# Gate logits of a hybrid encoder layer in seven-product units instead of eight-product tiles

## What was changed

Tiles 0 and 1 of each branch's gate logits are computed as before. The other six tiles of each branch are taken two at a time, which gives nine units a layer; each is seven products of four blocks (12 matmuls each) over quarters C11, C12, C21, C22 of two tiles by two halves. VectorE makes the weight sums, GpSimd their remainders. The block sums of the activations are made beside the plain tiles. The branch products of a unit's first tile stand after its P3, those of the second after P6 of the next unit. The merged tiles are kept in full and rounded at the end, and the first four groups of W_out take blocks 0 to 5 first. The loops over tiles are written out. The core of the diff (TensorE, then ScalarE, VectorE and GpSimd; constants ahead):

```diff
+PLAIN_M = 2
+GATE_U = 3 * (KD - PLAIN_M) // 2
+PLAIN_PAIRS = MIX_PROJ + 2 * PLAIN_M
+MIX_PAIRS = PLAIN_PAIRS + KD // 2
+MIX_GROUPS = 4 * MIX_PROJ + 12 * PLAIN_M + 2 * KD
+BRANCH_K = ((0, 2), (2, 6), (6, 8))
+BRANCH_BANKS = (4, 6, 7)
+QUARTERS = (("C11", 0, 0), ("C21", 0, 1), ("C12", 1, 0), ("C22", 1, 1))
...
+            def gates(l, g_end):
+
+                def product(what, u, lhs, b, begin, ready=None):
+                    slot, k0 = {"P1": (0, 0), "P2": (0, QK), "P6": (1, 0), "P5": (1, QK), "P7": (2, 0), "P4": (2, QK),
+                                "P3": (3, 0)}[what]
+                    for k in range(QK):
+                        if ready:
+                            ready(k)
+                        wh, wl = (w_tile(part, slot, k0 + k) for part in range(2))
+                        pe.matmul(bank(b), wh, lhs(0, k), start=begin and k == 0, stop=False, skip_group_check=True)
+                        pe.matmul(bank(b), wh, lhs(1, k), start=False, stop=False, skip_group_check=True)
+                        mm = pe.matmul(bank(b), wl, lhs(0, k), start=False, stop=k == QK - 1, skip_group_check=True)
+                    mm.then_inc(gu_prod, 1)
+
+                def branch(u, s):
+
+                    a, z = BRANCH_K[u % 3]
+                    pe.wait_ge(br_split, branch_no(l, u, s))
+                    for hf in range(2):
+                        r = 4 * u + 2 * s + hf
+                        if r >= 3:
+                            pe.wait_ge(br_out, 4 * GATE_U * l + r - 2)
+                        b = BRANCH_BANKS[r % 3]
+                        for k in range(a, z):
+                            wh, wl = (w_tile(part, 3, QK + branch_at(u, s)[0] + k - a) for part in range(2))
+                            pe.matmul(bank(b), wh, br_op(0, k, hf), start=k == a, stop=False)
+                            pe.matmul(bank(b), wh, br_op(1, k, hf), start=False, stop=False)
+                            mm = pe.matmul(bank(b), wl, br_op(0, k, hf), start=False, stop=k == z - 1)
+                        mm.then_inc(br_done, 1)
...
+                for u in range(GATE_U):
+                    at, a, d = GATE_U * l + u, BANK_A[u % 2], BANK_D[u % 2]
+                    first = u == 0
+                    pe.wait_ge(gu_w0_lo, at + 1)
+                    if u >= 2:
+                        pe.wait_ge(gu_c21_out, at - 1)
+                    else:
+                        pe.wait_ge(evac, g_end + (4 if u else 1))
+                    product("P1", u, lambda part, k: x_op(part, k, 0), a, True)
+                    if not first:
+                        pe.wait_ge(gu_c11_out, at)
+                    product("P2", u, lambda part, k: x_op(part, QK + k, 0), BANK_E, True)
+                    pe.wait_ge(gu_lo, low_gate("T2", l, u))
+                    pe.wait_ge(gu_snap1, at + 1)
+                    product("P6", u, lambda part, k: s_op(1, part, k), a, False, made(1) if first else None)
+                    if not first:
+                        branch(u - 1, 1)
+                    pe.wait_ge(gu_lo, low_gate("T1", l, u))
+                    if u >= 2:
+                        pe.wait_ge(gu_c12_out, at - 1)
+                    else:
+                        pe.wait_ge(evac, g_end + 4)
+                    product("P5", u, lambda part, k: s_op(0, part, k), d, True, made(0) if first else None)
+                    pe.wait_ge(gu_lo, low_gate("T3", l, u))
+                    pe.wait_ge(gu_snap2, at + 1)
+                    product("P7", u, lambda part, k: x_op(part, k, 1), a, False, s3_made if first else None)
+                    pe.wait_ge(gu_lo, low_gate("T4", l, u))
+                    pe.wait_ge(gu_snap3, at + 1)
+                    product("P4", u, lambda part, k: x_op(part, QK + k, 1), a, False)
+                    pe.wait_ge(gu_lo, low_gate("B22", l, u))
+                    pe.wait_ge(gu_c22_out, at + 1)
+                    product("P3", u, lambda part, k: s_op(2, part, k), d, False, made(2) if first else None)
+                    branch(u, 0)
+                branch(GATE_U - 1, 1)
...
-                for q in range(4):
-                    if q % 2 == 0:
-                        pe.wait_ge(mg_ready, 2 * KD * l + 2 * KD - 1 + q // 2)
-                    group(tile_of(po, q % 2), q % 2, go + q, q, mg_op, K8, q // 2)
-                pair_groups(po + 1, po + 1, go + 4, mg_op)
+                gates(l, g + 4 * MIX_PROJ + 12 * PLAIN_M)
+                po, go = PLAIN_PAIRS, g + 4 * MIX_PROJ + 12 * PLAIN_M
+
+                pe.wait_ge(gu_c21_out, GATE_U * (l + 1))
+                pe.wait_ge(gu_c12_out, GATE_U * (l + 1))
+                for ks in (range(6), range(6, KD)):
+                    for q in range(4):
+                        pe.wait_ge(w_split, tile_of(po, q % 2))
+                        for k in ks:
+                            pe.wait_ge(mg_ready, 2 * KD * l + MG_ORDER.index((k, q // 2)) + 1)
+                            wh, wl = (w_tile(part, q % 2, k) for part in range(2))
+                            pe.matmul(bank(q), wh, x_op(0, k, q // 2), start=k == 0, stop=False, skip_group_check=True)
+                            pe.matmul(bank(q), wh, x_op(1, k, q // 2), start=False, stop=False, skip_group_check=True)
+                            mm = pe.matmul(bank(q), wl, x_op(0, k, q // 2), start=False, stop=k == KD - 1, skip_group_check=True)
+                        if ks[-1] == KD - 1:
+                            mm.then_inc(group_done, 1)
+                pair_groups(po + 1, po + 1, go + 4, x_op)
...
+                def snap(u, what, into, b, old, done):
+                    products(what, u)
+                    if old:
+                        act.wait_ge(*old)
+                    copy(into, bank(b)).then_inc(done, 1)
+
+                def sigmoid(u, quarter, sem_, v):
+                    second = quarter in ("C12", "C22")
+                    act.wait_ge(sem_, v)
+                    alone(act)
+                    act.activation(gate_at(u, quarter), gate_at(u, quarter), ACT.Sigmoid,
+                                   bias=pcol(l, PC_BG + u % 3 * KD + gate_tile(u, second))).then_inc(gu_sig, 1)
...
+                def branch_high(u, s):
+                    act.wait_ge(br_in[s], branch_in(l, u, s))
+                    copy(branch_cols(0, u, s), branch_raw(u, s)).then_inc(br_hi_made, 1)
...
+                for u in range(GATE_U):
+                    at, a = GATE_U * l + u, BANK_A[u % 2]
+                    final = u == GATE_U - 1
+                    if u:
+                        sigmoid(u - 1, "C12", gu_scaled, scaled_no(u - 1, 3))
+                    snap(u, "P1", s1[u % 2][:, :], a, (gu_c11_out, at - 1) if u >= 2 else None, gu_snap1)
+                    sigmoid(u, "C11", gu_scaled, scaled_no(u, 1))
+                    if u:
+                        branch_high(u - 1, 1)
+                    snap(u, "P6", u2[u % 2][:, :], a, (gu_c12_out, at - 1) if u >= 2 else None, gu_snap2)
+                    if final:
+                        merged_high(range(0, 2))
+                        pair_high(PLAIN_PAIRS, 0, None)
+                        merged_high(range(2, 4))
+                        products("P5", u)
+                        pair_high(PLAIN_PAIRS, 1, None)
+                        merged_high(range(4, 6))
+                    else:
+                        w0_high(u + 1)
+                        t_high("T1", u + 1, "P5")
+                        t_high("T2", u + 1, "P6")
+                    snap(u, "P7", u3[:, :], a, (gu_c22_out, at) if u else None, gu_snap3)
+                    if not final:
+                        t_high("T3", u + 1, "P7")
+                    sigmoid(u, "C22", gu_scaled, scaled_no(u, 2))
+                    if final:
+                        merged_high(range(6, 8))
+                        branch_high(u, 0)
+                        branch_high(u, 1)
+                        merged_high(range(8, 10))
+                        products("P4", u)
+                        merged_high(range(10, 12))
+                    else:
+                        t_high("T4", u + 1, "P4")
+                        branch_high(u, 0)
+                    sigmoid(u, "C21", gu_c21_out, at + 1)
+                    if not final:
+                        b22_high(u + 1)
+                sigmoid(GATE_U - 1, "C12", gu_scaled, scaled_no(GATE_U - 1, 3))
+                merged_high(range(12, 16))
...
+                def quarter12(u):
+                    products("P3", u)
+                    dve.tensor_tensor(gate_at(u, "C12"), bank(BANK_D[u % 2]), u2[u % 2][:, :], ALU.add).then_inc(gu_c12_out, 1)
+
+                def scale12(u):
+                    scale_own(u, "C12", 0, (gu_c12_out, GATE_U * l + u + 1))
+
+                def branch_low(u, s):
+                    dve.wait_ge(br_hi_made, branch_no(l, u, s))
+                    dve.tensor_tensor(branch_cols(1, u, s), branch_raw(u, s), f32(branch_cols(0, u, s)),
+                                      ALU.subtract).then_inc(br_split, 1)
...
```

(178 more changed lines are left out.)

221 lines of the change are left out of this document (187 added, 34 removed).

## The computation

```python
proj = u @ w_in                                  # the last 3*1024 columns are the gate logits gl
...
gates = jax.nn.sigmoid(gl.reshape(bsz, n, N_BRANCH, D_MODEL) + b_gate.reshape(N_BRANCH, D_MODEL))
a0, a1 = POOL_WIDTH, POOL_WIDTH + ATT_WIDTH      # 256, 768
merged = (gates[:, :, 0] * (y_pool @ w_branch[:a0])
          + gates[:, :, 1] * (y_att @ w_branch[a0:a1])
          + gates[:, :, 2] * (y_conv @ w_branch[a1:]))
return merged @ w_out, ...
```

## Baseline

| | |
|---|---|
| time, median of 3 (lowest, highest) | 2654.51 us (2653.41, 2654.93) |
| time of the profiled execution | 2655.74 us |
| its span | 2653.9 us |
| TensorE matmuls | 17936, busy 2632.4 us (99%) |
| VectorE busy | 1705.1 us (64%) |
| ScalarE busy | 1073.1 us (40%) |
| GpSimd busy | 901.3 us (34%) |
| DMA | 210.44 MB, mean 79 GB/s |
| granted TensorE clock | 0.998 |

### One profiled run, no edit

The page is one execution under the profiler, slowest core; times in us unless marked ns, Lnnn a source line. Parts: engine busy times, 40 slices in busy tenths (PEclk is TensorE's granted clock), DMA queues, the critical chain, the costliest instruction groups (busy, mean ns, idle before and its releaser), DMA issues.

```text
span 2653.9 us, 52846 instructions
## 1 busy us (share of the span) xinstructions
PE 2632.4 (99%) x17936; PEld 2592.2 (98%) x17936; DVE 1705.1 (64%) x2592; ACT 1073.1 (40%) x1938; POOL 901.3 (34%) x730
## 2 busy tenths in 40 slices
PE   9999999999999999999999999999999999999998
PEld 8999999989999999999999999998999999999998
DVE  7888824664454888882488886266554457988623
ACT  5444513333333544452344444143333344444412
POOL 4655203140001565530256651043100035666112
PEclk9999999999999999999999999999999999999999
DMA  4232323212222222323222232231222222322321
GB/s 131 72 93 81 88 77 90 85 48 73 78 74 82 62 73 81 92 75 87 84 72 80 79 94 85 69 109 54 65 71 71 81 79 58 87 79 87 88 73 62
DMA packets 431022, 210.44 MB, mean 79 GB/s; under 512 B 44777, under 2 KB 429259, under 8 KB 430859
## 3 DMA queue, kind: packets, MB, share of 16 engines
q1 hardware_dynamic: 427252, 205.17, 27.0%
q10 hardware_dynamic: 3638, 3.51, 0.4%
HBM read 205.12 MB, written 5.29 MB: 79 GB/s over the span
## 4 chain that ended last, share of the span: by engine, by line
PE 92%; DVE 6%; ACT 1%; issue 1%; POOL 1%; DVEq 0%; ACTq 0%; POOLq 0%
PE ps L755 11%; PE ps L757 11%; PE ps L756 11%; PE ps L661 9%; PE ps L663 9%; PE ps L662 9%; PE ps L860 7%; PE ps L861 7%; PE ps L862 7%; PE ps L691 5%; PE ps L743 4%; DVE mid_lo L2022 2%; PE ps L1010 1%; PE ps L988 1%; PE ps L891 1%
## 5 line engine op out<-in xcount | busy, mean ns | idle before, releaser
L2447 POOL TENSOR_TENSOR w_lo<-raw,w_hi 128x512 fp32r<-128x512 f32 x288 | 426.5, 1491 | 362.9 <-ACT w_hi L1193 361.2
L755 PE MATMUL ps<-x_r,w_hi 128*128 128x320 f32 x1728 | 534.2, 309 | 0.0
L757 PE MATMUL ps<-x_r,w_lo 128*128 128x320 f32 x1728 | 534.0, 309 | 0.0
L1761 DVE TENSOR_TENSOR w_lo<-raw,w_hi 128x1024 fp32r<-128x1024 f32 (+1 forms) x236 | 289.8, 1232 | 340.7 <-ACT w_hi L1201 340.6
L2398 POOL TENSOR_TENSOR acc_y<-acc_y,sq 128x320 f32<-128x320 f32 x95 | 95.3, 1003 | 1086.8 <-ACT sq L1211 1083.4
L756 PE MATMUL ps<-x_r,w_hi 128*128 128x320 f32 x1440 | 445.0, 309 | 0.0
L1201 ACT ACTIVATE w_hi<-raw 128x1024 fp32r<-128x1024 f32 (+1 forms) x244 | 248.9, 1026 | 470.7 <-PE ps L862 293.9
L860 PE MATMUL ps<-mid_hi,w_hi 128*128 128x320 f32 x1392 | 433.6, 311 | 5.1 <-DVE mid_lo L2022 4.5
L861 PE MATMUL ps<-mid_lo,w_hi 128*128 128x320 f32 x1392 | 430.2, 309 | 0.0
L862 PE MATMUL ps<-mid_hi,w_lo 128*128 128x320 f32 x1392 | 430.1, 309 | 0.0
L661 PE MATMUL ps<-x_r,w_hi 128*128 128x320 f32 x1088 | 345.3, 317 | 0.0
(11 more groups left out here) (235 smaller groups left out, 5093.0 us busy)
## 6 DMA issues: line engine op xcount, KB each, us to landing
raw<-in_ffn_w_gate_dram SPq DMA_DIRECT2D x352, 128.0 KB, 2.3
raw<-in_ffn_w_up_dram SPq DMA_DIRECT2D x352, 128.0 KB, 2.3
raw<-in_ffn_w_down_dram SPq DMA_DIRECT2D x348, 128.0 KB, 2.2
raw<-in_w_in_dram SPq DMA_DIRECT2D x304, 128.0 KB, 2.3
raw<-in_w_branch_dram SPq DMA_DIRECT2D x64, 128.0 KB, 2.6
raw<-in_w_out_dram SPq DMA_DIRECT2D x64, 128.0 KB, 2.3
raw<-in_ffn_w_down_dram SPq DMA_DIRECT2D x68, 64.0 KB, 1.9
rows<-in_x_prompt_dram SPq DMA_DIRECT2D x4, 512.0 KB, 6.0
```

What stands on the lines that cost most here:

```text
L755: pe.matmul(bank(b), wh, lhs(0, k), start=begin and k == 0, stop=False, skip_group_check=True)
L757: mm = pe.matmul(bank(b), wl, lhs(0, k), start=False, stop=k == QK - 1, skip_group_check=True)
L1761: dve.tensor_tensor(w_cols(1, hi_slot, 0, nk), raw_cols(raw_slot, 0, nk), f32(w_cols(0, hi_slot, 0, nk)), ALU.subtract).then_inc(w_split, 1)
L2447: pool.tensor_tensor(w_cols(1, slot, k0, k0 + QK), src, f32(w_cols(0, slot, k0, k0 + QK)), ALU.subtract).then_inc(ws_lo, 1)
```

## Measured

The kernel now needs 2.0% more time.

The changed kernel takes 2707.9 us (median of 4, 2706.0 to 2708.1) where the kernel before takes 2654.0 us (2653.4 to 2654.9): ratio 1.0201, 95% interval 1.0183 to 1.0219. It is slower by 54 us, outside the forecast range. The profiled execution took 2707.94 us, its span is 2706.1 us.

What follows compares the result with a forecast made beforehand. TensorE, busy 99% of the span, was taken as the bound. 2654.5 - 31.7 + 2 x 27 = 2677 us, taken as 2672 because late chains partly hide each other; range 2644 to 2690 us in 8 of 10 cases.

Steps and rivals of the forecast that it cites:

- 27 us of waits a layer: Gate stretch of each layer: added hand-overs TensorE must wait for, 7, 13, 3 and 4 us, counted for two layers.
- the 5 us taken off: Whole kernel: the sum of 2677 us was lowered to 2672, as one late chain partly hides the next.
- the fourth, the entry: First unit, behind the last plain tile with sums, differences and snapshots queued: an estimated 4 us a layer.
- the third, the first tile's branch products: First tile's branch weights, behind T4' after P4: 0.2 to 0.6 us a unit, 3 us a layer.
- The gain: Gate stretch: 108 fewer matmuls a layer on TensorE, 15.8 us a layer, 31.7 us in all.
- P4 behind the copy of P7's bank: Between P7 and P4: ScalarE's copy, a drain and two hand-overs stop TensorE 0.8 us a unit, 7 us a layer.
- Second tile's branch products behind P6: After P6: weights rounded behind a chain from P2's end, 1.4 us for five tiles, 1.9 for three, 13 a layer.
- One late chain partly hides the next: Across the stops of a layer: waits overlap in part, so 2672 us was taken in place of the summed 2677.
- The chance of the other side: ScalarE and VectorE run ahead, only P7-to-P4 copy and entry stop TensorE: 2645 us; faster by over 0.2% given 0.2.

## Afterwards

### Why the prediction missed: right side, right kinds of stop, too few microseconds

**The main cause.** The change takes 108 matmuls a layer off TensorE, worth 15.8 us, and breaks its work into steps of 12 matmuls (1.76 us) that wait for ScalarE and VectorE; TensorE then loses 38.1 us a layer in the gate stretch to stops, to restarts (the first matmul behind a stop holds the next back by 0.1 us) and to half clock, and 3.4 at its ends, where it did not stop before: 25.5 us more a layer. With nothing moved but the place of the rounding and remainder of the branch weights (both tiles' ahead of the sigmoid or of T4' that they stood behind), the kernel took 2673.6 in place of 2707.9 us. Those two hand-overs are 34 us, nearly two thirds of the 54 us lost; they come from the order of instructions in two engines' programs.

**Where the miss lies.** The forecast had 27 us of waits a layer and took 25 for its time; the trace has 41.3 (25.5 more, and 15.8 saved). It put 16 of them on those two hand-overs, and they cost 18.5: 10.0 and 8.5. It put 7 on P4 behind a copy, which cost 7.7. It put 4 on the entry of the stretch and nothing on its ends, its last unit and the clock, and these cost 15. Two layers of 14.3 us too little and the 5 us taken off are 33.6 of the 36 us missed. So the term that failed most is the fourth, the entry, and behind it the third, the first tile's branch products.

**The gain: right.** The forecast said 216 matmuls at 0.147 us, 31.7 us. The trace has 216 matmuls fewer, at the same 0.147 us.

**P4 behind the copy of P7's bank: right in size, not in reach.** P4 adds into the bank that P7 has filled, so ScalarE's copy stands between them. Said 0.8 us a unit (the parts named add to 0.94, less the 0.15 that pass anyway before the next matmul); measured 0.78, and 0.07 of restart. With the copy 0.54 us later in eight units a layer the kernel took 2721.4 us, 13.5 more, where the wait at P4 alone would have given 8.6: C22, its sigmoid and, behind that in ScalarE's program, the first tile's branch weights hang on the same copy, and the clock stood at half for longer in the first unit.

**Second tile's branch products behind P6: too large.** Their weights are rounded behind a chain that starts at P2. Said 1.4 and 1.9 us, 13 us a layer; measured 0.96 and 1.44, 9.1 and 0.9 of restarts. The chain from P2's last matmul start to the branch products was 2.9 and 3.3 us, not 3.1 and 3.7, and the stop is what is left after 12 matmuls and one more issue. With these weights rounded ahead of the sigmoid of C11 the kernel took 2691.8 us, 16.2 fewer.

**First tile's branch products behind P3: far too small.** Said 0.2 to 0.6 us, 3 us a layer, for weights rounded behind T4' (a weight sum of the next unit, which ScalarE rounds once P4 has ended). Measured 0.47 to 1.10 us, 7.6 a layer and 0.9 of restarts; with these weights taken up behind the snapshot the kernel took 2690.1 us, 17.8 fewer, of which its trace shows 16.0 in the stretch. The chain itself was right (T4' rounded when P4 ends, then the branch weights, then their remainder). What was wrong, as the rows show it, is the last link: the remainder was taken at 417 ns, its length on an undisturbed VectorE, and here it stands beside GpSimd's remainder work. The chain of waits of the kernel after in one unit (start us, us, what), from the last matmul of P7 to the branch products; TensorE's P4 and P3 run beside it:

```profile
734.79 0.16 PE ps L1163
734.98 0.45 ACT u L1383
735.45 0.50 DVE diag L2611
735.97 1.12 DVE diag L2525
737.14 0.07 issue
737.21 0.40 ACT diag L1766
737.60 0.07 issue
737.68 0.45 ACT w_hi L1383
738.20 0.41 ACT w_hi L1383
738.63 1.31 DVE w_lo L2536
739.99 0.42 PE ps L1177
```

The remainder (738.63) took 1.31 us, and the scaling of C22 (735.97) 1.12 us. The same two operations in the same kernel, where GpSimd is idle, take 0.42 us (the remainder for the second tile) and 0.49 us (the scaling of C11). P4's last matmul ended at about 737.6, so the longer scaling cost next to nothing in this unit: T4' (737.68) had to wait for P4 besides. GpSimd runs through that time without a break:

```profile
735.45 4.20 POOL L2979 TENSOR_TENSOR w_lo<-raw,w_hi 128x512 fp32r<-128x512 f32 x3
```

The 0.89 us that the remainder lost are more than this stop of 0.84 us; with four blocks it lost 0.67 (1.36 in place of 0.69) of a stop of 1.10. No run took GpSimd's work away, so this share rests on the rows; with the two instructions moved, the remainder took 1.50 us and no stop was left. The Trainium skill states in SBUF — State Buffer, section "Who interferes with whom", that a VectorE instruction with two SBUF inputs contends with a GpSimd instruction that reads SBUF, and that one with at most one, outside the two-port modes, does not; the trace agrees, since C22's own addition, with one input in PSUM, took 0.50 us beside the same GpSimd instructions.

**The entry and the ends: the step that failed most, said 4 us a layer, measured 15.** The forecast named sums, differences and snapshots queued behind the last plain tile, and priced them by an estimate without rows. The stops of the first unit are 8.6 us: 2.34 ahead of P1, 0.69 ahead of P6, 2.25 ahead of P7, 3.08 ahead of P4 (0.78 of them as in every unit), and 0.2 elsewhere. Ahead of P1 the chain of waits of the kernel after reads:

```profile
653.33 0.50 DVE scaled L2430
653.93 0.04 ACT sig L1919
654.40 1.57 ACT w_hi L1383 x2
656.00 1.46 DVE w_lo L2494
```

The rounding of the first unit's weights (two instructions from 654.40) stands behind the last plain sigmoid in ScalarE's program, and that sigmoid waits for a scaling on VectorE; the remainder of eight blocks follows. The ends of the stretch add 3.4, and a bank that comes free late in the last unit 1.0. And TensorE's clock fell, which the forecast did not have at all: 2.8 us a layer at half clock, see below. Part of that was covered by the wait behind it: in layer 0 of the run with the second tile's weights taken early, P1 ran at full clock, and the stop ahead of P6 was 2.16 us in place of 0.69. No run changed the order at the entry or the ends, so how much of the 15 us could be had back is open.

**"One late chain partly hides the next": false.** Taking 5 us off the sum of 2677 rested on this. Both rounding orders mended at once gave 34.3 us, alone 16.2 and 17.8. The chain behind one stop starts from a product that comes after it, so the stops add up. With the second tile's weights alone taken early, the first tile's stops even grew, by 5 us over both layers.

**The chance of the other side.** The forecast gave faster a chance of 0.2, should ScalarE and VectorE run ahead (2645 us). As the programs stood this could not hold: ScalarE sat idle for 2.46 us ahead of the sigmoid of C11 with the next weights long loaded, since that sigmoid stood ahead of them and was itself waiting for TensorE's P2. Even with both rounding orders mended the kernel took 2673.6 us.

**How deep the stops go.** With the branch products moved over the copy between P7 and P4, the kernel took 2676.0 us, no better than 2673.6, and with the copy and the remainder put first besides, 2675.1. The stop at P4 then went away and new ones came, at weights whose load now began only when the moved products had freed their one buffer. No order tried brought the change below the kernel before.

### What to carry to other kernels

Here fewer matmuls did not pay, because the steps were shorter than the hand-over chains that ended them: before splitting TensorE's work into steps of a dozen matmuls, write down for each step, the first and last ones too, which chain must end under it, from the TensorE result that starts it, through the program order of every engine on the way. Work that depends on nothing recent (rounding a weight that has long been loaded) belongs ahead of instructions that wait for TensorE; that order alone was worth 34 us here. Take VectorE's durations from rows where GpSimd is as busy as it will be there, and before moving a consumer later, look at which buffer it frees.

### What the runs showed of the hardware

- An elementwise VectorE instruction with both inputs in SBUF took 1.30 us in place of 0.42 (128x256) beside GpSimd's remainders, and 1.36 in place of 0.69 (128x512), in each of the first eight units; in the ninth, with GpSimd idle, it took 0.42.
- TensorE's granted clock fell to half (1.2 in place of 2.4 GHz) twice in the first unit of each layer. Matmuls then started 0.27 us apart in place of 0.147: in most of P1, behind a stop of 2.34 us, and in P4 and the start of P3, behind stops of 2.25 and 3.08 us; 1.4, 1.0 and 0.4 us were lost. The windows view of the kernel after (stretch and its length in us, busy us and instructions of TensorE, its weight loads, VectorE, ScalarE and GpSimd, then the granted clock and the DMA's share and GB/s):

```profile
657.40:660.70 3.30, 3.20 (x12) 3.20 (x13) 3.20 (x6) 1.45 (x3) 2.01 (x2) 0.50 0.00 0
661.00:674.00 13.00, 7.49 (x48) 6.77 (x48) 10.55 (x15) 5.60 (x13) 5.30 (x5) 1.00 0.36 101
674.50:677.80 3.30, 3.30 (x14) 3.30 (x13) 1.25 (x2) 1.06 (x2) 1.90 (x2) 0.50 0.00 0
```

- The length of one stop does not decide it. In layer 0 of the run with the second tile's weights taken early, P1 came behind the same stop of 2.33 us at full clock, and the fall stood in P7. In the kernel before, the clock stood at 0.50 from 911.4 to 914.7 us, behind stops of 0.69 and 0.92 us at the start of an FFN. In the steady units of the changed kernel, with stops of 0.8 to 1.4 us, it did not fall (1.00 from 696 to 813 us). The Trainium skill says in TensorE: Matmul & The Clock Gate, Part 1, that the throttled state is the default and activity releases it; the trace agrees in that the clock came back while matmuls ran without a stop. Another such fall stood in the start of the profiled run of the changed kernel (0.50 from 19.1 to 22.4 us), outside the changed part, and cost about 1.6 us there.
- The first matmul behind a stop lasted 0.38 to 0.42 in place of 0.31 us and held the next one back by 0.07 to 0.1 us.
